# Output projection and second feed-forward matrix of the second layer: high weights times high and low inputs in one 512-column product

## The chip, the cores and the metric

The kernel runs on one NeuronCore of a Trainium2 chip. Its engines are TensorE (PE), VectorE (DVE), ScalarE (ACT), GpSimd (POOL), and the queue SP, which here only starts DMAs. Every engine runs its own list of instructions in order; they meet through semaphores. The metric is the device time of one execution in microseconds, the median of several.

## The reference, cut to what matters

Two layers of a diffusion transformer over 256 latent tokens and 256 context tokens of width 1024. The second layer computes the context only as far as its keys and values are needed, so from its merge on it works on 256 columns (`LAT`), where the first layer works on 512 (`T`).

```
x = x + g1 * (merged @ w_out[l])                              # output projection
h = rms_norm(x) * norm2_g * (1 + sc2) + sh2
x = x + g2 * (square(relu(h @ w_ff1[l])) @ w_ff2[l])          # w_ff1 1024x4096, w_ff2 4096x1024
```

All of it is float32.

## The kernel before, in words

Activations lie transposed: features on the 128 partitions, tokens along the free axis. A float32 product is made from three products of a shorter format (`F32R`): weights and inputs are each split into a high part, which is the rounded value, and a low part, which is the rest. For each of the contraction's 128-row steps `k` the PE runs high weights x high inputs, high weights x low inputs and low weights x high inputs, all into one PSUM bank. I call these three matmuls a triple. They stand in `parted` (L531 to L533) for the projections and in `ff_multiply` (L1075 to L1077) for the feed-forward part. In the second layer each of the three has 256 columns.

The output projection (`("wo", l, m)`) has 8 output tiles m with 8 triples each. Its weights come in four blocks of 256 columns, two tiles to a block. ACT makes the high part of a block in two halves (`part_high`, L1340, or `split_high`, L1381, for feed-forward blocks) and DVE the low part (`part_low`, L1804, or `split_low`, L1830).

The second feed-forward matrix (`("f2", l, b, half)`) has 8 tiles b in two halves of the hidden width, with 16 triples for each tile and half. That is 256 triples. The first one has 256 triples too, 32 of them in `ff_first` (L1090 to L1095) and 224 in `ff_multiply`. One feed-forward block f is 16 triples of either kind.

After each finished tile DVE adds it to the residual stream (`residual`, L2287): `X = ps * gate + X`, one scalar_tensor_tensor from PSUM. In the output projection ACT then squares the tile (`square`, L1266, the last one L1262), DVE sums the squares (`sum_square`, L1791), and PE reduces them over the partitions (`norm_sum`, L667 and L670). ACT takes ln and exp (L1291, L1293), DVE and ACT make the normalised input (L1761, L1306, L1780), and `ff_first` begins.

The order on ACT around the output projection is written out by hand in `norm`: high part of block 1, squares 0 and 1, high part of block 2, squares 2 and 3, high part of block 3, square 4, `split_high(0)`, squares 5 and 6, `split_high(1)`, square 7. The order on DVE is: low part of block 1, residuals 0 and 1, low part of block 2, residual 2, sum, residual 3, sum, low part of block 3, residual 4, sum, `split_low(0)`, residual 5, sum, residual 6, sum of square 5, sum of square 6, residual 7, `split_low(1)`, and then the norm.

Weights arrive by DMA in a ring of three slots. A bank of PSUM is free again when its residual is done; six banks take turns.

Of the kernel before, what the change touches and what calls it, by code (L numbers as in the profile page):

```python
# [14 lines left out]
ALU = mybir.AluOpType  # L15
# [7 lines left out]
P = 128  # L23
D = 1024
KD = D // P
LAT = 256
T = 512
# [126 lines left out]
def ff_block(l, f):  # L154

    half, i = divmod(f, 2 * KD)
    return ("ff1", l, KD * half + i) if i < KD else ("ff2", l, i - KD, half)

def ff_product(l, f, j=1):  # L160

    kind, _, b, *half = ff_block(l, f)
    return ("f1", l, 2 * b + j) if kind == "ff1" else ("f2", l, b, half[0])
# [45 lines left out]
def build(nc, io, reached):  # L209

    with ExitStack() as ctx:
# [5 lines left out]
        def signal(name):  # L217
            signals[name] = Signal(ctx.enter_context(nc.semaphore(name)), reached.get(name, {}))
            return signals[name]
# [24 lines left out]
        with ExitStack() as shared:  # L244
            H, OUT, ACC, arena, X, ring = [shared.enter_context(nc.sbuf_tensor(name, [P, units * T], F32))
                                  for name, units in (("H", KD), ("OUT", 4), ("ACC", KD), ("arena", 45), ("X", KD),
                                                      ("ring", SLOTS * SLOT // T))]
        parts = ctx.enter_context(nc.sbuf_tensor("parts", [P, (3 * KD + 4 + 45 + SLOTS * SLOT // T) * T], F32R))
        X = X[:, :].rearrange("p (k t) -> p k t", k=KD)
# [5 lines left out]
        def unit(i, n=1):  # L255
            return arena[:, i * T:(i + n) * T]
# [14 lines left out]
        modv = modt[:, :].rearrange("p (l m s) -> p l m s", l=2, m=48)  # L271
# [19 lines left out]
        def ff_parts(l, f):  # L291

            if f == 2:
                a = 73 * T + (place[ff_block(l, f)] % SLOTS) * SLOT
                return whi[0], parts[:, a:a + 2048]
            return W_PARTS[f % 2]
# [8 lines left out]
        MG_W = part(58, 1)[:, 0:256].rearrange("p (k c) -> p k c", k=KD)  # L305
        XR = unit(0, KD).rearrange("p (k t) -> p k t", k=KD)

        def high_of(part):

            return HQ_HI if part == ("in", "hq") else whi[PARTED.index(part) % 2]  # L310

        def low_of(l, part):

            a = 73 * T + (place[part_key(l, part)] % SLOTS) * SLOT
            return parts[:, a:a + SLOT]
# [10 lines left out]
        for n, L in enumerate([1, 2, 4, 8, 16, 32, 64, 128]):  # L326
            w = 4 * (T // L)
# [78 lines left out]
        s_x = signal("residual")  # L406
# [61 lines left out]
        def read(eng, name):  # L468

            eng.wait_ge(*product.at(name))  # L470
            return bank_of(name)

        def freed(name, sig, event):

            new_frees[name] = (sig, event)
# [13 lines left out]
        def _(pe):  # L489
# [3 lines left out]
            def bank(name, fixed=None):  # L493

                b = ROTATING + fixed if fixed is not None else turn[0] % ROTATING
                turn[0] += fixed is None
                before = holder.get(b)
                if before is not None and frees:
                    sig, event = frees[before]
                    pe.wait_ge(*signals[sig].at(event))  # L500
                holder[b] = name
                new_banks[name] = b
                return PS[b]

            def dense(name, w, cols, rhs, kt, n, m=P):
# [4 lines left out]
                                     start=(k == 0), stop=(k == kt - 1))  # L510
                last.then_inc(*product.up(name))

            def split(l, part):

                kind, c = part[0], 256
                if kind == "in":
                    a, b = IN_COLS[part[1]]
                    c = b - a
                return [w[:, 0:KD * c].rearrange("p (k c) -> p k c", k=KD) for w in (high_of(part), low_of(l, part))]

            def parted(key, l, part, j, x_hi, x_lo, n, first=None, m=P):

                w_hi, w_lo = split(l, part)
                ps = bank(key)
                c = slice(j * P, j * P + m)
                for k in range(KD):
                    if j == 0 and k % 4 == 0:
                        pe.wait_ge(*s_ml.at(("w", l, part, k // 4)))
                    if first:
                        pe.wait_ge(*s_ml.at((first, l, k)))  # L530
                    pe.matmul(ps[0:m, 0:n], w_hi[:, k, c], x_hi[:, k, 0:n], start=(k == 0), stop=False)  # L531
                    pe.matmul(ps[0:m, 0:n], w_hi[:, k, c], x_lo[:, k, 0:n], start=False, stop=False)  # L532
                    last = pe.matmul(ps[0:m, 0:n], w_lo[:, k, c], x_hi[:, k, 0:n], start=False, stop=(k == KD - 1))  # L533
                last.then_inc(*product.up(key))

            def value_step(l, name, j, k, ps):
# [522 lines left out]
            def ff_multiply(l, f):  # L1059

                nt = T if l == 0 else LAT
                kind, _, b, *half = ff_block(l, f)
                kt, width = (KD, 256) if kind == "ff1" else (16, P)
                w_hi, w_lo = [w.rearrange("p (k c) -> p k c", k=kt) for w in ff_parts(l, f)]
                x_hi, x_lo = (H_HI, H_LO) if kind == "ff1" else (HID_HI, HID_LO)
                for j in range(width // P):
                    key = ff_product(l, f, j)
                    ps = bank(key)
                    c = slice(j * P, (j + 1) * P)
                    for k in range(kt):  # L1070
                        if j == 0 and k % (kt // 2) == 0:
                            pe.wait_ge(*s_wlo.at((l, f, k // (kt // 2))))
                        if f % (2 * KD) == KD:
                            pe.wait_ge(*s_f2.at(("hid", l, 16 * half[0] + k)))
                        pe.matmul(ps[:, 0:nt], w_hi[:, k, c], x_hi[:, k, 0:nt], start=(k == 0), stop=False)  # L1075
                        pe.matmul(ps[:, 0:nt], w_hi[:, k, c], x_lo[:, k, 0:nt], start=False, stop=False)  # L1076
                        last = pe.matmul(ps[:, 0:nt], w_lo[:, k, c], x_hi[:, k, 0:nt], start=False, stop=(k == kt - 1))  # L1077
                    last.then_inc(*product.up(key))

            def ff_first(l):  # L1080
# [19 lines left out]
            for l in range(DEPTH):  # L1100
                nt = T if l == 0 else LAT
# [76 lines left out]
                for f in range(1, FF_STEPS):  # L1178
                    if f > 1:
                        ff_multiply(l, f)  # L1180
                    if f - 1 in FF_PACKS and l == 0:
                        modulation_columns(FF_PACKS[f - 1])
                    for key in extra(l, "ff", f - 1) if f else []:
                        modulation(key)
# [65 lines left out]
        def _(act):  # L1250
# [79 lines left out]
            def part_high(l, part):  # L1330

                before = before_part(l, part) if part in PARTED else None
                if before:
                    act.wait_ge(*product.at(before))
                raw = weights(act, part_key(l, part))
                hi = high_of(part)
                a, b = IN_COLS[part[1]] if part[0] == "in" else (0, 256)
                h = KD * (b - a) // 2
                for x in range(2):
                    act.activation(hi[:, h * x:h * (x + 1)], raw[:, h * x:h * (x + 1)], ACT.Copy)\  # L1340
                        .then_inc(*s_mh.up(("w", l, part, x)))
# [398 lines left out]
        def _(dve):  # L1740
# [53 lines left out]
            def part_low(l, part):  # L1794

                i = place[part_key(l, part)]
                raw = ring[:, (i % SLOTS) * SLOT:(i % SLOTS + 1) * SLOT]
                hi, lo = high_of(part), low_of(l, part)
                a, b = IN_COLS[part[1]] if part[0] == "in" else (0, 256)
                h = KD * (b - a) // 2  # L1800
                for x in range(2):
                    c = slice(h * x, h * (x + 1))
                    dve.wait_ge(*s_mh.at(("w", l, part, x)))
                    dve.tensor_tensor(lo[:, c], raw[:, c], hi[:, c], ALU.subtract).then_inc(*s_ml.up(("w", l, part, x)))  # L1804
# [471 lines left out]
            def residual(l, product_key, event):  # L2276

                nt = T if l == 0 else LAT
                _, _, w, m = event
                ps = read(dve, product_key)  # L2280
                freed(product_key, "residual", event)
                x = X if w else XR
                for s in range(nt // LAT):
                    a = slice(s * LAT, (s + 1) * LAT)
                    if s and m == KD - 1 and event[0] == "x":
                        last.then_inc(*s_x.up(("first", *event[1:])))
                    last = dve.scalar_tensor_tensor(out=X[:, m, a], in0=ps[:, a],  # L2287
                                                    scalar=modv[:, l, 16 + 24 * w + m, s:s + 1], in1=x[:, m, a],
                                                    op0=ALU.mult, op1=ALU.add)
                last.then_inc(*s_x.up(event))  # L2290
# [18 lines left out]
            for l in range(DEPTH):  # L2309
                nt = T if l == 0 else LAT  # L2310
# [325 lines left out]
```

## Time and profile before

| what | value |
|---|---|
| median of 3 runs | 1652.9 us |
| the three runs | 1651.52, 1653.56, 1652.9 us |
| span of the profiled execution | 1651.1 us |
| PE busy | 1575.7 us, 95% |
| DVE busy | 782.3 us, 47% |
| ACT busy | 637.9 us, 39% |
| mean granted TensorE clock | 0.986 |

The span runs from the first to the last instruction of one profiled execution on the one core. The profile lists the time of that execution only as this span, so it is set beside the median of the runs above. Matmuls overlap in the records, and a matmul's listed duration is longer than the distance to the next one; the distance between starts is what counts. PE busy at 95% says that PE hardly ever stands still, not that it runs at its peak.

### The profile page before, as it was taken

What the parts mean: (1) busy time and instruction counts of PE and PEld (TensorE: products, weight loads), DVE (VectorE), ACT (ScalarE), POOL (GpSimd) and SP (SyncE); (2) the same over time, 40 slices, a digit from 0 to 9 for tenths busy, and PEclk for the clock granted to TensorE, in tenths of its full rate; (3) what the DMA queues carried; (4) which work ended last, traced back from release to release, by engine and by line L of the source; (5) the groups of instructions that cost most, each with busy time, mean ns of one, the idle gap of its engine ahead of it and who ended that gap; (6) DMA issues with size and microseconds to landing.
All of it is one profiled execution on the core that took longest, in us unless ns stands there. A gap on an engine that the chain in (4) does not pass through costs nothing.

```text
span 1651.1 us, 24820 instructions
## 1 busy us (share of the span) xinstructions
PE 1575.7 (95%) x10540; PEld 1276.4 (77%) x10540; DVE 782.3 (47%) x1225; ACT 637.9 (39%) x959; POOL 201.6 (12%) x172
## 2 busy tenths in 40 slices
PE   5999999999999999899999999999999999999998
PEld 3888776765567777677777777688888768999998
DVE  4386236643633235532222323568367564565553
ACT  5623233262443233332113322452344555465452
POOL 0000002232001120121002200000004301112130
PEclk9999999999999999999999999999999999999999
DMA  8231323222131243254353534332231324455452
GB/s 355 103 105 53 134 90 115 76 76 91 37 115 58 90 160 117 84 196 190 133 198 129 193 139 180 101 128 80 84 144 60 119 94 147 141 187 197 179 182 100
DMA packets 36446, 212.83 MB, mean 129 GB/s; under 512 B 3888, under 2 KB 7344, under 8 KB 12656
## 3 DMA queue, kind: packets, MB, share of 16 engines
q1 hardware_dynamic: 36336, 211.24, 34.6%
q8 instruction: 84, 1.38, 0.3%
q14 instruction: 26, 0.21, 0.0%
HBM read 209.13 MB, written 2.10 MB: 128 GB/s over the span
## 4 chain that ended last, share of the span: by engine, by line
PE 88%; DVE 5%; DMA 3%; ACT 2%; issue 1%; SPq 0%; DVEq 0%; ACTq 0%
PE ps L1075 10%; PE ps L1076 10%; PE ps L1077 10%; PE ps L531 10%; PE ps L533 9%; PE ps L532 9%; PE ps L509 5%; PE ps L586 3%; PE ps L712 2%; PE ps L905 2%; PE ps L542 1%; DMA arena<-in_w_mod 1%; PE ps L543 1%; PE ps L544 1%; PE ps L1020 1%
## 5 line engine op out<-in xcount | busy, mean ns | idle before, releaser
L531 PE MATMUL ps<-parts,whi 128*128 128x512 f32 (+1 forms) x928 | 331.4, 357 | 13.2 <-issue 3.8
L533 PE MATMUL ps<-parts 128*128 128x512 f32 (+1 forms) x960 | 329.8, 343 | 0.0
L1077 PE MATMUL ps<-parts 128*128 128x512 f32 (+1 forms) x960 | 323.2, 337 | 0.0
L532 PE MATMUL ps<-parts,whi 128*128 128x512 f32 (+1 forms) x928 | 318.7, 343 | 0.0
L1075 PE MATMUL ps<-parts 128*128 128x512 f32 (+1 forms) x928 | 315.3, 340 | 0.0
L1076 PE MATMUL ps<-parts 128*128 128x512 f32 (+1 forms) x928 | 312.6, 337 | 0.0
L1830 DVE TENSOR_TENSOR parts<-ring,parts 128x1024 fp32r<-128x1024 f32 x124 | 147.6, 1232 | 248.8 <-ACT parts L1381 248.8
L1381 ACT ACTIVATE parts<-ring 128x1024 fp32r<-128x1024 f32 x124 | 124.4, 1050 | 266.1 <-PE ps L1077 254.6
L1804 DVE TENSOR_TENSOR parts<-ring,whi 128x1024 fp32r<-128x1024 f32 (+1 forms) x136 | 162.4, 1236 | 113.8 <-ACT whi L1340 113.7
L531 PEld LDWEIGHTS ps<-parts,whi 128*128 128x128 f32 x928 | 175.3, 189 | 49.1 <-issue 27.3
L533 PEld LDWEIGHTS ps<-parts 128*128 128x128 f32 x960 | 181.2, 189 | 23.1
L1075 PEld LDWEIGHTS ps<-parts 128*128 128x128 f32 x928 | 176.5, 190 | 28.6 <-issue 11.1
L1077 PEld LDWEIGHTS ps<-parts 128*128 128x128 f32 x960 | 182.5, 190 | 19.1
L532 PEld LDWEIGHTS ps<-parts,whi 128*128 128x128 f32 x928 | 175.4, 189 | 22.4 <-issue 1.4
L1076 PEld LDWEIGHTS ps<-parts 128*128 128x128 f32 x928 | 176.5, 190 | 17.4
L1340 ACT ACTIVATE whi<-ring 128x1024 fp32r<-128x1024 f32 (+1 forms) x136 | 134.8, 1043 | 80.6 <-DMA ring<-in_w_in 35.0
L2444 POOL TENSOR_TENSOR SG<-RS 128x512 f32<-128x512 f32 (+1 forms) x64 | 78.8, 1239 | 436.7 <-ACT RS L1391 436.5
L1493 ACT ACTIVATE SG<-ps 128x512 f32<-128x512 f32 (+1 forms) x64 | 31.1, 488 | 180.9 <-PE ps L533 180.8
L2454 POOL TENSOR_TENSOR arena<-arena,tb 128x512 f32<-128x512 f32 x24 | 27.7, 1168 | 595.2 <-ACT arena L1534 595.0
L509 PE MATMUL ps<-OUT,ring 128*128 128x512 f32 (+1 forms) x256 | 93.0, 485 | 1.0 <-DVE RS L2101 1.0
L2434 POOL TENSOR_TENSOR ACC<-ACC,SG 128x512 f32<-128x512 f32 (+1 forms) x48 | 52.2, 1089 | 334.0 <-DVE SG L2042 334.0
L2042 DVE SCALAR_TENSOR_TENSOR SG<-SG,ps 128x512 f32<-128x512 f32 (+1 forms) x48 | 26.5, 553 | 114.2 <-PE ps L509 110.5
(270 smaller groups left out, 1997.4 us busy)
## 6 DMA issues: line engine op xcount, KB each, us to landing
ring<-in_w_ff SPq DMA_DIRECT2D x64, 1024.0 KB, 4.6
ring<-in_w_in SPq DMA_DIRECT2D x60, 1024.0 KB, 4.9
ring<-in_w_mod SPq DMA_DIRECT2D x40, 1024.0 KB, 4.7
arena<-in_w_mod SPq DMA_DIRECT2D x8, 1024.0 KB, 21.0
ring<-in_w_branch SPq DMA_DIRECT2D x32, 256.0 KB, 5.2
ring<-in_w_out SPq DMA_DIRECT2D x8, 1024.0 KB, 4.9
arena<-in_tables_rt SPq DMA_DIRECT2D x2, 1280.0 KB, 7.6
X<-in_x SPq DMA_DIRECT2D x2, 1024.0 KB, 8.9
```

The lines of the kernel that those rows point to most:

```text
L509: last = pe.matmul(ps[0:m, 0:n], w[:, k, cols:cols + m], rhs[:, k, 0:n], start=(k == 0), stop=(k == kt - 1))
L531: pe.matmul(ps[0:m, 0:n], w_hi[:, k, c], x_hi[:, k, 0:n], start=(k == 0), stop=False)
L532: pe.matmul(ps[0:m, 0:n], w_hi[:, k, c], x_lo[:, k, 0:n], start=False, stop=False)
L533: last = pe.matmul(ps[0:m, 0:n], w_lo[:, k, c], x_hi[:, k, 0:n], start=False, stop=(k == KD - 1))
L1075: pe.matmul(ps[:, 0:nt], w_hi[:, k, c], x_hi[:, k, 0:nt], start=(k == 0), stop=False)
L1076: pe.matmul(ps[:, 0:nt], w_hi[:, k, c], x_lo[:, k, 0:nt], start=False, stop=False)
L1077: last = pe.matmul(ps[:, 0:nt], w_lo[:, k, c], x_hi[:, k, 0:nt], start=False, stop=(k == kt - 1))
L1340: act.activation(hi[:, h * x:h * (x + 1)], raw[:, h * x:h * (x + 1)], ACT.Copy)\
L1381: act.activation(ff_parts(l, f)[0][:, a], raw[:, a], ACT.Copy).then_inc(*s_whi.up((l, f, x)))
L1804: dve.tensor_tensor(lo[:, c], raw[:, c], hi[:, c], ALU.subtract).then_inc(*s_ml.up(("w", l, part, x)))
L1830: dve.tensor_tensor(lo[:, a], raw[:, a], hi[:, a], ALU.subtract).then_inc(*s_wlo.up((l, f, x)))
L2444: pool.tensor_tensor(SG[:, m % 3, 0:nt], r, r, ALU.mult).then_inc(*s_fp.up(("sq", l, m)))
```

## The change

```diff
+        def joined(first, second):
+
+            step = second.offset - first.offset
+            return bass.AP(first.tensor, first.offset, [list(first.ap[0]), [step, 2], [1, LAT]])

+            def three(ps, m, n, w_hi, w_lo, x_hi, x_lo, first, final, halves=False):
+
+                if halves:
+                    pe.matmul(ps[0:m, :].rearrange("p (x t) -> p x t", x=2), w_hi, joined(x_hi, x_lo),
+                              start=first, stop=final)
+                else:
+                    pe.matmul(ps[0:m, 0:n], w_hi, x_hi, start=first, stop=False)
+                    pe.matmul(ps[0:m, 0:n], w_hi, x_lo, start=False, stop=False)
+                return pe.matmul(ps[0:m, 0:n], w_lo, x_hi, start=False, stop=final, skip_group_check=halves)

@@ parted
-                    pe.matmul(ps[0:m, 0:n], w_hi[:, k, c], x_hi[:, k, 0:n], start=(k == 0), stop=False)
-                    pe.matmul(ps[0:m, 0:n], w_hi[:, k, c], x_lo[:, k, 0:n], start=False, stop=False)
-                    last = pe.matmul(ps[0:m, 0:n], w_lo[:, k, c], x_hi[:, k, 0:n], start=False, stop=(k == KD - 1))
+                    last = three(ps, m, n, w_hi[:, k, c], w_lo[:, k, c], x_hi[:, k, 0:n], x_lo[:, k, 0:n],
+                                 k == 0, k == KD - 1, key[0] == "wo" and n == LAT)

@@ ff_multiply
-                        pe.matmul(ps[:, 0:nt], w_hi[:, k, c], x_hi[:, k, 0:nt], start=(k == 0), stop=False)
-                        pe.matmul(ps[:, 0:nt], w_hi[:, k, c], x_lo[:, k, 0:nt], start=False, stop=False)
-                        last = pe.matmul(ps[:, 0:nt], w_lo[:, k, c], x_hi[:, k, 0:nt], start=False, stop=(k == kt - 1))
+                        last = three(ps, P, nt, w_hi[:, k, c], w_lo[:, k, c], x_hi[:, k, 0:nt], x_lo[:, k, 0:nt],
+                                     k == 0, k == kt - 1, kind == "ff2" and nt == LAT)

@@ residual
+                if l:
+                    gain = modv[:, l, 16 + 24 * w + m, 0:1]
+                    part = ("low", *event)
+                    dve.scalar_tensor_tensor(out=X[:, m, 0:LAT], in0=ps[:, LAT:T], scalar=gain, in1=x[:, m, 0:LAT],
+                                             op0=ALU.mult, op1=ALU.add).then_inc(*s_x.up(part))
+                    dve.wait_ge(*s_x.at(part))
+                    dve.scalar_tensor_tensor(out=X[:, m, 0:LAT], in0=ps[:, 0:LAT], scalar=gain, in1=X[:, m, 0:LAT],
+                                             op0=ALU.mult, op1=ALU.add).then_inc(*s_x.up(event))
+                    return
```

## Rows read from the trace of the kernel before

**Rows 1.** The page: busy time, share of the span and count of PE's instructions.
```profile
PE 1575.7 (95%) x10540; PEld 1276.4 (77%) x10540; DVE 782.3 (47%) x1225; ACT 637.9 (39%) x959; POOL 201.6 (12%) x172
```
**Rows 2.** Timeline of ACT, second feed-forward matrix: start us, us, instruction [idle before].
```profile
1518.64 2.01 ACT L1381 ACTIVATE parts<-ring 128x1024 fp32r<-128x1024 f32 x2 [3.75 <-PE ps L1077]
1524.40 2.01 ACT L1381 ACTIVATE parts<-ring 128x1024 fp32r<-128x1024 f32 x2 [3.75 <-PE ps L1077]
```
**Rows 3.** Timeline of ACT during the second layer's output projection.
```profile
1439.87 1.99 ACT L1340 ACTIVATE whi<-ring 128x1024 fp32r<-128x1024 f32 x2
...
1444.79 1.99 ACT L1340 ACTIVATE whi<-ring 128x1024 fp32r<-128x1024 f32 x2
...
1448.98 1.99 ACT L1381 ACTIVATE parts<-ring 128x1024 fp32r<-128x1024 f32 x2
...
1453.58 0.42 ACT L1266 ACTIVATE ACC<-X 128x256 f32<-128x256 f32 x1 [0.31 <-DVE X L2287]
1454.08 2.01 ACT L1381 ACTIVATE parts<-ring 128x1024 fp32r<-128x1024 f32 x2
1455.99 0.40 ACT L1262 ACTIVATE ACC<-X 128x256 f32<-128x256 f32 x1
```
**Rows 4.** Timeline of DVE in the same stretch.
```profile
1443.23 0.48 DVE L2287 SCALAR_TENSOR_TENSOR X<-ps,modt,arena 128x256 f32<-128x256 f32 x1
...
1443.96 0.48 DVE L2287 SCALAR_TENSOR_TENSOR X<-ps,modt,arena 128x256 f32<-128x256 f32 x1
...
1455.29 0.48 DVE L2287 SCALAR_TENSOR_TENSOR X<-ps,modt,arena 128x256 f32<-128x256 f32 x1 [0.84 <-PE ps L533]
```
**Rows 5.** Timeline of PE: last step of tile 0, end of the projection, start of the next stage.
```profile
1434.48 0.39 PE L531 MATMUL ps<-parts,whi 128*128 128x256 f32 x1
...
1455.09 0.60 PE L667 MATMUL ps<-ACC,tf 128*128 128x256 f32 x2
1456.44 0.70 PE L670 MATMUL ps<-ACC,tf 128*128 128x256 f32 x2 [0.76 <-ACT ACC L1262]
1459.41 0.55 PE L1090 MATMUL ps<-parts 128*128 128x256 f32 x1 [2.27 <-ACT parts L1306]
```
**Rows 6.** The chain that ended last, one piece: start us, us, what.
```profile
1449.52 4.54 DMA ring<-in_w_ff
```
**Rows 7.** The chain that ended last, and SP's timeline: the kernel's end.
```profile
1645.43 0.48 DVE X L2287
...
1645.94 0.59 SPq L1245 DMA_DIRECT2D out<-X  x1
```
**Rows 8.** Timeline of PE in the first layer's feed-forward part.
```profile
802.11 0.39 PE L1075 MATMUL ps<-parts 128*128 128x512 f32 x1
...
805.96 0.39 PE L1077 MATMUL ps<-parts 128*128 128x512 f32 x1
```
**Rows 9.** Groups by shape: L1020 reads its operand in one piece, L1008 in two.
```profile
L1020 PE MATMUL ps<-arena 96*128 96x512 f32 x32 | 15.7, 612 | 0.0
...
L1008 PE MATMUL ps<-arena,tf 96*96 96x512 f32 x16 | 7.7, 602 | 0.0
```
**Rows 10.** Timeline of DVE: three instructions, the third waits for the second.
```profile
1346.43 0.69 DVE L2257 TENSOR_TENSOR arena<-ps,arena 96x512 f32<-96x512 f32 x1 [0.47 <-PE ps L1008]
1347.04 0.68 DVE L2260 TENSOR_TENSOR arena<-arena 96x512 f32<-96x512 f32 x1
1347.75 0.69 DVE L2263 TENSOR_TENSOR arena<-arena 96x512 f32<-96x512 f32 x1
```
**Rows 11.** Busy time by window: window, its length, busy us of PE, PEld, DVE, ACT, POOL, granted clock, DMA share, GB/s.
```profile
1462.00:1463.00 1.00, 1.00 (x8) 1.00 (x8) 1.00 (x4) 0.71 (x2) 0.00 (x0) 0.74 1.02 434
```
**Rows 12.** Timeline of PE: a restart after a longer pause, in the first layer.
```profile
368.07 0.77 PE L531 MATMUL ps<-parts,whi 128*128 128x512 f32 x1 [3.37 <-DVE SG L2042]
...
373.33 0.56 PE L531 MATMUL ps<-parts,whi 128*128 128x512 f32 x1
373.73 0.40 PE L532 MATMUL ps<-parts,whi 128*128 128x512 f32 x1
```

## Prediction

> **What bounds the kernel now.** I read the page first: PE is busy for 95% of the span [rows 1], so a shorter PE list is worth something wherever nothing else ends later. The share is an average, so I went to the two stages that change.
>
> In the second feed-forward matrix the timeline of ACT shows a steady beat. Each weight split starts 5.76 us after the last, released by PE, and ACT had been idle for 3.75 us [rows 2]. One beat is 16 triples, so a 256-column matmul takes 5.76/48 = 0.1200 us. PE alone bounds this stage.
>
> The output projection is another case. The reader is to see in ACT's timeline that the high parts start at 1439.87, 1444.79 and 1448.98, and that each comes just after a square [rows 3]. The square waits for a residual, and the residual stands on DVE behind the low part of the block before, which waits for ACT's high part. So ACT and DVE run a loop of their own, high part, low part, residual, square, next high part, and it doesn't wait for PE: tiles 2 and 3 are added at 1443.23 and 1443.96 [rows 4], while PE, at 2.88 us a tile back from its end at 1455.09 [rows 5], had finished tile 2 at 1440.7 and tile 3 at 1443.6. The last splits are the end of this loop. Square 6 starts at 1453.58, the high part of block 1 of the feed-forward weights at 1454.08, and square 7 only behind that, at 1455.99 [rows 3], although residual 7 was done at 1455.77 [rows 4]. The norm and the next stage's first matmul at 1459.41 hang on square 7 [rows 5]. The chain of waits goes the same way, with one difference: it enters the loop through the DMA that lands at 1454.06 [rows 6]; square 6 with ACT's pitch of 0.32 would have let the split start at 1453.90. The loop thus has a slack of only 0.16 to 0.18 us against that DMA.
>
> The end is PE, one residual at 1645.43 and the output's DMA at 1645.94 [rows 7].
>
> **The change part by part.**
>
> *The joined matmul.* In the first layer 17 distances between 512-column matmuls take 805.96 - 802.11 = 3.85 us, 0.2265 us each [rows 8]. At 2.4 GHz 512 columns take 0.2133 and 256 take 0.1067, so both widths carry the same 0.013 us on top. A triple falls from 3 x 0.1200 = 0.360 to 0.2265 + 0.1200 = 0.3465 us, which is 0.0135 less, with one weight load fewer. The trace has no `F32R` operand in two pieces. The nearest rows are a float32 matmul with such an operand, 0.602 us on the mean, and one with an operand in one piece, 0.612 [rows 9]: no penalty. Bounds for the joined one: 0.2133 (nothing but its columns) and 0.240 (two of 256, no gain). I take 0.2265.
>
> By the Trainium skill, TensorE: Matmul & The Clock Gate, section "Wait — 56ns, not 53.3ns?", a warm matmul carries some 2.5 ns beyond its columns. By that rule 256 triples would give back only 0.6 us. The distances above show 13 ns at both widths, so the trace disagrees for this format.
>
> *Second feed-forward matrix.* 256 x 0.0135 = -3.46 us, all on the path by rows 2. DVE gets a second instruction of 0.48 there in every beat, and ACT and DVE have over 2 us to spare in each.
>
> *Output projection on PE.* Tile 0 is held at its last step until 1434.48 by the low part of the merged input [rows 5], so it gains next to nothing. Tiles 1 to 7 gain 8 x 0.0135 = 0.108 each, 0.75 us in all. I cost this at nothing, since PE isn't what square 7 waits for.
>
> *The residual in two steps.* The second instruction waits for the first. The nearest rows: without a wait DVE starts the next one 0.61 us after a 0.69 us instruction (1347.04 - 1346.43); with a wait on the one before, 0.71 us after one of 0.68, so 0.03 us after its end [rows 10]. For the residual: 0.48 + 0.03 = 0.51 us later, both for X and for everything behind it on DVE. The lower bound is 0.40, the distance with no wait. I take 0.51.
>
> The Trainium skill, VectorE: DVE Perf Modes, section "The DRAIN you can't avoid", says that a semaphore between two chained instructions costs nothing extra. By it each would cost 0.40, and seven of them 0.8 us less in the sum below. The trace disagrees by the 0.10 us between the two distances.
>
> *What the loop makes of it.* Residuals 0 and 1 stand before the high part of block 2, 2 and 3 before that of block 3, 4 before `split_high(0)`, 5 and 6 before `split_high(1)`. That is 7 x 0.51 = 3.57 us, less the slack of 0.18, so 3.39 us: `split_high(1)` starts at 1457.47 and square 7 at 1459.38. Residual 7 is on DVE at about 1457.9 and ends by 1459.0, so it is hidden behind the split. PE notices on the way: block 3's first low half comes at about 1449.1, tile 6 could start at 1448.8, so PE waits some 0.35 us, off the path. PE ends the projection at about 1454.7 and then stands still.
>
> *The clock.* Before, PE paused for 2.27 us and restarted at 1459.41 [rows 5], at half clock (1.2 GHz): in the window from 1462 to 1463 the mean is 0.74, so full clock is back at about 1462.5, 3.1 us after the restart [rows 11]. Now PE is idle from 1454.7 until the sums of squares at 1458.0, so I expect the last of them (0.70 us at full clock, [rows 5]) at half clock: 0.43 us more on the path for its 4 passes of 256 columns. After a longer pause, 3.37 us, the trace shows a restart at 368.07 and full clock from about 373.4, 5.3 us later [rows 12]. Half of the time between 3.1 and 5.3 is lost, 0 to 1.1 us; I take 0.9, near the row with the longer pause. Both together: +1.33, bounds 0 and 1.6.
>
> *The end.* One more instruction after the last matmul: +0.51 [rows 7, 10].
>
> *Sum.* +3.39 (loop) + 1.33 (clock) - 3.46 (feed-forward) + 0.51 (end) = +1.77 us against the execution of 1651.1 us. The median of the runs is 1652.9, 1.8 above that span, and the same difference applies to both kernels. So 1654.7 us.
>
> **The rivals.**
>
> *The loop doesn't slip.* If DVE's second instruction finds cover that I don't see, or the loop had slack at each turn, only the PE terms remain: -3.46 + 0.51 = -2.95, and another 0.16 if the loop now follows an earlier DMA. 1649.8 us. For it: PE is the engine at 95%. Against it: square 7 starts behind the split and not behind residual 7 [rows 3, 4].
>
> *The operand in two pieces costs more.* If the joined matmul takes 0.240 us, the gain of 3.46 is gone and the loop, clock and end remain: +5.2, 1658.1 us. This is the case on the other side. It decides from 0.2325 us on, where the sum passes +3.3. For it: no row has this format with two pieces. Against it: [rows 9].
>
> *A small constant in each matmul.* If the cost beyond the columns were not that of each matmul, the joined one would take 0.2375 (two times 0.1200 less 0.0025) and the sum would be +1.77 + 256 x 0.011 = +4.6, 1657.5 us. Against it stands the distance in rows 8. It is the rule of the Trainium skill's TensorE page, cited above, that would lead there.
>
> *The clock falls deeper.* If PE stays at half clock through a whole further restart as long as that of rows 12, another 2.6 us is lost, 1657.3 us. For it: PE now pauses three times in a row. Against it: each restart in the trace is over within 5.3 us.
>
> **How the numbers follow.** I take 0.2% (3.3 us) as what can be told from no change. Forecast, the loop slips and the rest follows: 0.64, its own range 1652.7 to 1656.6, of which 0.57 lies within 3.3 us and 0.07 above. Loop without slip: 0.17, of which 0.07 faster by more than 0.2% and 0.10 the same. Two pieces cost more: 0.09, slower. Small constant: 0.03, slower. Clock deeper: 0.05, slower. The last 0.02 is spread over other things, half faster and half the same. That gives faster 0.08, same 0.68, slower 0.24. The range of 1650.6 to 1657.3 leaves out the far case of two pieces and most of the case without slip, 0.2 together.
>
> **What would show it.** Right: beats of 16 x 0.3465 = 5.54 us in place of 5.76; residual pairs 0.51 us apart; square 7 near 1459.4 and the first matmul of `ff_first` near 1463.2 with PE idle for some 3 us before the sums; full clock 4 to 5 us after; the last beats of the kernel end on two residual instructions. Wrong: beats of 5.76 or more (the operand), high parts of blocks 2 and 3 at their old times (the loop), or `ff_first` no later than 1460.

## The result and the profile after

Over 22 runs of each kernel the changed kernel takes 1655.62 us (1653.33 to 1660.8) and the kernel before 1652.61 (1650.59 to 1657.46). The ratio is 1.002, 95% interval 1.0012 to 1.0027: slower by 3.0 us. The interval doesn't contain 1, but the difference is inside the 0.2% (3.3 us) that the prediction counts as no change. The profiled execution has a span of 1652.9 us, and its time was 1654.69.

The page of the changed kernel has 320 matmuls fewer than [rows 1], and PE is no less busy:
```profile
PE 1578.1 (95%) x10220; PEld 1262.4 (76%) x10220; DVE 793.8 (48%) x1249; ACT 637.8 (39%) x959; POOL 201.6 (12%) x172
```
ACT's timeline during the second layer's output projection, which answers to [rows 3] (start us, us, engine, line, instruction, shapes, idle before; `...` marks lines left out):
```profile
1433.09 1.28 ACT L1285 ACT_TABLE_LOAD   x1
...
1440.02 1.99 ACT L1353 ACTIVATE whi<-ring 128x1024 fp32r<-128x1024 f32 x2
...
1445.98 2.00 ACT L1353 ACTIVATE whi<-ring 128x1024 fp32r<-128x1024 f32 x2
...
1450.69 2.00 ACT L1394 ACTIVATE parts<-ring 128x1024 fp32r<-128x1024 f32 x2
...
1456.64 1.99 ACT L1394 ACTIVATE parts<-ring 128x1024 fp32r<-128x1024 f32 x2
1458.53 0.40 ACT L1275 ACTIVATE ACC<-X 128x256 f32<-128x256 f32 x1
```
The loop starts behind an activation table load. In the trace before the load is this line:
```profile
1433.98 1.28 ACT L1272 ACT_TABLE_LOAD   x1
```
Here it begins 0.89 us earlier, although no instruction of ACT or DVE ahead of it was changed. Equal work ahead of the load takes a different time in each execution, by up to some us in the traces below, so I count from this load on. By that count the two high parts of `part_high` are 1.04 and 2.08 us late, the two splits 2.60 and 3.45, and square 7 is 3.43 us late.

DVE's timeline shows where the 0.51 us forecast for each residual comes from. It answers to [rows 4]; L2299 and L2302 are the two steps of a residual:
```profile
1443.37 0.48 DVE L2299 SCALAR_TENSOR_TENSOR X<-ps,modt,arena 128x256 f32<-128x256 f32 x1
1443.89 0.48 DVE L2302 SCALAR_TENSOR_TENSOR X<-ps,modt,X 128x256 f32<-128x256 f32 x1
1444.29 0.42 DVE L1804 TENSOR_TENSOR ACC<-ACC 128x256 f32<-128x256 f32 x1
1444.63 0.48 DVE L2299 SCALAR_TENSOR_TENSOR X<-ps,modt,arena 128x256 f32<-128x256 f32 x1
```
The two starts are 0.52 us apart (0.51 for residual 3), and residual 3 begins 1.26 us after residual 2, where it was 0.73.

PE's timeline, in answer to [rows 5]. PE stands still three times: 3.12, 0.98 and 2.30 us, the idle times in brackets. The last sum of squares (L684) takes 1.22 us in place of 0.70:
```profile
1453.94 0.28 PE L526 MATMUL ps<-parts 128*128 128x256 f32 x1
1457.34 0.67 PE L681 MATMUL ps<-ACC,tf 128*128 128x256 f32 x2 [3.12 <-DVE ACC L1804]
1458.99 1.22 PE L684 MATMUL ps<-ACC,tf 128*128 128x256 f32 x2 [0.98 <-ACT ACC L1275]
1462.51 0.55 PE L1103 MATMUL ps<-parts 128*128 128x256 f32 x1 [2.30 <-ACT parts L1319]
```
The projection's matmuls end no later than the old ones did. Its last one starts 20.85 us after the load, where before the next step of PE, the first sum of squares, comes right behind the last one at 1455.09, 21.11 us after the load. So PE, or a bank of PSUM that is held longer, isn't what delays square 7.

Windows of PE's busy time (window, length, busy us and count, granted clock, DMA share, GB/s), in answer to [rows 11]:
```profile
1460.00:1463.00 3.00, 0.70 (x3) 0.50 0.80 254
1463.00:1466.00 3.00, 3.00 (x19) 0.62 0.48 202
1466.00:1469.00 3.00, 3.00 (x28) 1.00 0.00 0
```
The granted clock is 0.50 (1.2 GHz) until about 1465.3, 2.8 us after the restart.

In the second feed-forward matrix ACT's splits again come at a steady beat, in answer to [rows 2]:
```profile
1527.04 2.01 ACT L1394 ACTIVATE parts<-ring 128x1024 fp32r<-128x1024 f32 x2 [3.64 <-PE ps L526]
1532.69 2.02 ACT L1394 ACTIVATE parts<-ring 128x1024 fp32r<-128x1024 f32 x2 [3.64 <-PE ps L526]
```
5.65 us for 16 triples. I call what is left of a triple, one matmul of 512 columns and one of 256, a pair. A pair takes 0.3533 us (127 distances in a row), not the 0.3465 forecast: 6.8 ns of the expected 13.5 ns are missing. PE's timeline there, whose 512-column starts (L521) are 0.35, 0.35 and 0.36 apart in turn:
```profile
1529.67 0.40 PE L521 MATMUL ps<-parts 128*128 128x512 f32 x1
1529.90 0.28 PE L526 MATMUL ps<-parts 128*128 128x256 f32 x1
1530.02 0.40 PE L521 MATMUL ps<-parts 128*128 128x512 f32 x1
1530.25 0.28 PE L526 MATMUL ps<-parts 128*128 128x256 f32 x1
1530.37 0.40 PE L521 MATMUL ps<-parts 128*128 128x512 f32 x1
1530.61 0.28 PE L526 MATMUL ps<-parts 128*128 128x256 f32 x1
1530.73 0.40 PE L521 MATMUL ps<-parts 128*128 128x512 f32 x1
```
The end, in answer to [rows 7]:
```profile
1646.68 0.48 DVE L2299 SCALAR_TENSOR_TENSOR X<-ps,modt,X 128x256 f32<-128x256 f32 x1 [4.66 <-PE ps L526]
1647.20 0.48 DVE L2302 SCALAR_TENSOR_TENSOR X<-ps,modt,X 128x256 f32<-128x256 f32 x1
1647.72 0.61 SPq L1258 DMA_DIRECT2D out<-X  x1
```

### The profile page after: what moved, and what is told of

Its sections match the earlier page's. It is cut to its first block, busy times and chain, and to the rows that moved or that the text cites. A ratio compares the mean times of both kernels' runs of the same rounds, so it can differ in the third digit from the quotient of the medians.

```text
span 1652.9 us, 24204 instructions
## 1 busy us (share of the span) xinstructions
PE 1578.1 (95%) x10220; PEld 1262.4 (76%) x10220; DVE 793.8 (48%) x1249; ACT 637.8 (39%) x959; POOL 201.6 (12%) x172
## 3 DMA queue, kind: packets, MB, share of 16 engines
q8 instruction: 81, 1.33, 0.3%
## 4 chain that ended last, share of the span: by engine, by line
PE 88%; DVE 6%; ACT 3%; DMA 2%; issue 2%; SPq 0%; POOL 0%; DVEq 0%; ACTq 0%
PE ps L526 19%; PE ps L524 18%; PE ps L525 17%; PE ps L514 5%; PE ps L521 4%; PE ps L600 3%; PE ps L726 2%; PE ps L919 2%; PE ps L556 2%; PE ps L557 1%; PE ps L558 1%; PE ps L1034 1%; PE ps L656 1%; DVE parts L1817 1%; PE ps L663 1%
## 5 line engine op out<-in xcount | busy, mean ns | idle before, releaser
L526 PE MATMUL ps<-parts 128*128 128x512 f32 (+1 forms) x1920 | 652.9, 340 | 0.0
L526 PEld LDWEIGHTS ps<-parts 128*128 128x128 f32 x1920 | 363.9, 190 | 42.1
L524 PE MATMUL ps<-parts,whi 128*128 128x512 f32 (+1 forms) x896 | 324.8, 363 | 13.1 <-issue 3.8
L525 PE MATMUL ps<-parts,whi 128*128 128x512 f32 (+1 forms) x896 | 312.3, 349 | 0.0
L524 PE MATMUL ps<-parts 128*128 128x512 f32 (+1 forms) x704 | 253.8, 360 | 0.0
L525 PE MATMUL ps<-parts 128*128 128x512 f32 (+1 forms) x704 | 250.8, 356 | 0.0
L524 PEld LDWEIGHTS ps<-parts,whi 128*128 128x128 f32 x896 | 170.0, 190 | 49.8 <-issue 27.6
L525 PEld LDWEIGHTS ps<-parts,whi 128*128 128x128 f32 x896 | 170.4, 190 | 22.8 <-issue 1.4
L524 PEld LDWEIGHTS ps<-parts 128*128 128x128 f32 x704 | 133.3, 189 | 29.6 <-issue 11.5
L525 PEld LDWEIGHTS ps<-parts 128*128 128x128 f32 x704 | 133.4, 190 | 18.1
L521 PE MATMUL ps<-parts 128*128 128x512 f32 x256 | 90.5, 399 | 0.0
L1851 DVE TENSOR_TENSOR parts<-SG,parts 128x512 fp32r<-128x512 f32 (+1 forms) x64 | 40.5, 653 | 82.6 <-POOL SG L2466 66.2
```

The costliest lines, as they stand in the source:

```text
L521: pe.matmul(ps[0:m, :].rearrange("p (x t) -> p x t", x=2), w_hi, joined(x_hi, x_lo), start=first, stop=final)
L524: pe.matmul(ps[0:m, 0:n], w_hi, x_hi, start=first, stop=False)
L525: pe.matmul(ps[0:m, 0:n], w_hi, x_lo, start=False, stop=False)
L526: return pe.matmul(ps[0:m, 0:n], w_lo, x_hi, start=False, stop=final, skip_group_check=halves)
```

## The experiments

My theory: the loss comes from the slip of the ACT and DVE loop, which the second residual step causes, and PE's part of the change is a gain. The rivals were that the joined matmul or PE's side of the projection costs the time. The table has, for every kernel, the two parts of its own trace from ACT's table load on: until the first matmul of `ff_first`, and from there to the end of the span. The number of runs stands behind each median. Each ratio is against runs of the kernel before that were made beside it, with medians of their own: 1653.13 us for e1, e2, e3 and e6, 1652.65 for e4 and e5, 1653.0 for e7 to e10.

| kernel | load to `ff_first` | `ff_first` to end | median us (runs) | ratio, 95% interval |
|---|---|---|---|---|
| before | 25.43 | 191.69 | 1652.61 (22) | |
| changed | 29.42 | 190.38 | 1655.62 (22) | 1.002, 1.0012 to 1.0027 |
| e1_ff2_only | 25.81 | 190.48 | 1651.96 (11) | 0.9993, 0.9979 to 1.0006 |
| e2_wo_only | 29.39 | 193.02 | 1656.24 (12) | 1.0015, 1.0006 to 1.0023 |
| e3_wo_twice | 29.38 | 193.03 | 1657.76 (12) | 1.0024, 1.0013 to 1.0034 |
| e6_wo_single | 25.34 | 190.61 | 1651.29 (12) | 0.999, 0.998 to 0.9999 |
| e4_one_piece | 29.40 | 190.42 | 1654.83 (12) | 1.0015, 1.0007 to 1.0024 |
| e5_grouped | 29.38 | 191.87 | 1657.38 (12) | 1.002, 1.0008 to 1.0032 |
| e7_best | 25.71 | 190.18 | 1649.76 (11) | 0.998, 0.9972 to 0.9989 |
| e8_fill | 28.88 | 189.15 | 1652.23 (11) | 0.9993, 0.998 to 1.0007 |
| e9_best_fill | 25.62 | 187.68 | 1647.89 (5) | 0.9966, 0.9953 to 0.9979 |
| e10_before_fill | 25.73 | 190.32 | 1651.92 (12) | 0.9997, 0.9984 to 1.0009 |

**One half of the change at a time.** e1_ff2_only has the joined product in the feed-forward matrix alone (here and below, `...` marks where a diff is cut):
```diff
-                                 k == 0, k == KD - 1, key[0] == "wo" and n == LAT)
+                                 k == 0, k == KD - 1, False)
...
-                if l:
+                if l and w:
```

> The joined product in the second feed-forward matrix alone; the second layer's output projection and its residual as before. My theory (DVE's second residual instruction lengthens the loop of ACT and DVE in the projection): square 7 and the first matmul of ff_first stay at their old distance, beats of 5.65 us, so -1.7 +0.5 = -1.2 us against the kernel before, 1651.4. Rival (the slip comes from PE or from the feed-forward side): about as slow as the changed kernel, 1655.6.

The first matmul of `ff_first` is back near its old distance, 25.81 us where before has 25.43. ACT's timeline explains the 0.38 us: its last split waited for the DMA that brings its weights:
```profile
1453.70 0.42 ACT L1279 ACTIVATE ACC<-X 128x256 f32<-128x256 f32 x1 [0.31 <-DVE X L2309]
1454.59 2.00 ACT L1394 ACTIVATE parts<-ring 128x1024 fp32r<-128x1024 f32 x2 [0.47 <-DMA ring<-in_w_ff]
1456.50 0.40 ACT L1275 ACTIVATE ACC<-X 128x256 f32<-128x256 f32 x1
```
The second part is 1.21 us shorter than before. The median is 1651.96, 1.2 us below the 1653.13 of before in these runs; the interval reaches across no change.

e2_wo_only, the other half:
```diff
-                                     k == 0, k == kt - 1, kind == "ff2" and nt == LAT)
+                                     k == 0, k == kt - 1, False)
...
-                if l:
+                if l and not w:
```

> The joined product in the output projection alone, second feed-forward matrix as before. My theory: square 7 3.4 us later against the loop's start, last sum of squares at half clock, +3.4 +0.5 = +3.9 us, less or more by the clock after the restart: 1656.5, within 1 us. Rival (no slip from the loop): within 0.8 us of before or faster, since PE gains 0.75 us there.

`ff_first` starts 3.96 us late, as in the changed kernel. The interval lies above no change, so this half is slower alone. The median is 3.1 us above the one before. The two halves add up to +1.9 us on the medians where the whole change has +3.0. The intervals, some 2 us to either side for e1, don't tell these apart.

**The slip without a changed matmul, and the matmul without the slip.** e3_wo_twice puts this ahead of the old residual, with all matmuls those of before:
```diff
+                if l and not w:
+                    part = ("low", *event)
+                    dve.scalar_tensor_tensor(out=X[:, m, 0:LAT], in0=ps[:, 0:LAT],
+                                             scalar=modv[:, l, 16 + m, 0:1], in1=x[:, m, 0:LAT],
+                                             op0=ALU.mult, op1=ALU.add).then_inc(*s_x.up(part))
+                    dve.wait_ge(*s_x.at(part))
```

> The kernel before, with the projection's residual of the second layer made twice into the same place with DVE's wait between (same result); no matmul is changed. My theory: the loop slips as in the changed kernel, seven times 0.51 less 0.18, square 7 about 3.4 us later, and the time is +3.4 to +4.5 us. Rival (the slip belongs to the joined matmul or to banks held longer): no change.

29.38 us to `ff_first`, to 0.04 us the figure of the changed kernel, and a median 4.6 us above that of before. DVE's second instruction, with the wait ahead of it, is enough by itself.

e6_wo_single is the counterpart, the changed kernel with the old residual in the projection. It adds only the left half of the bank, so it leaves high weights times low inputs of the projection out of the result; PE's work is that of the changed kernel:
```diff
-                if l:
+                if l and w:
```

> The changed kernel, but in the projection the residual adds only the left half of the bank, in one instruction: high weights times low inputs of the projection is left out of the result. PE's work is that of the changed kernel. My theory: no slip, ff_first starts at its old distance or up to 0.2 us earlier, and the time is that of the variant with the joined product in the feed-forward matrix alone, about 1651.3. Rival (PE's part of the change in the projection costs the time): as slow as the changed kernel, 1655.6.

25.34 us to `ff_first`, although PE and the banks are those of the changed kernel. The last split starts right behind square 6, and in this trace it doesn't wait for a DMA:
```profile
1453.26 2.00 ACT L1394 ACTIVATE parts<-ring 128x1024 fp32r<-128x1024 f32 x2
1455.17 0.40 ACT L1275 ACTIVATE ACC<-X 128x256 f32<-128x256 f32 x1
```
That split comes 20.00 us after the table load (1433.26 here), 0.10 less than before, and `ff_first` 0.09 less. The median is 1.8 us below the one before. These two kernels settle the slip: it is DVE's instruction, and the joined matmul has no part in it.

**Where half of the joined product's gain went.** Two causes came to mind for the missing 6.8 ns of a pair: the operand in two pieces, and the change between 512 and 256 columns at every matmul. e4_one_piece lays the second layer's low part of the hidden values beside the high part, so that the operand is one piece of 512 columns:
```diff
-                x_hi, x_lo = (H_HI, H_LO) if kind == "ff1" else (HID_HI, HID_LO)
+                x_hi, x_lo = (H_HI, H_LO) if kind == "ff1" else (HID_HI, HID_HI[:, :, LAT:T] if l else HID_LO)
...
-                dve.tensor_tensor(HID_LO[:, m % 16, 0:nt], SG[:, m % 3, 0:nt], HID_HI[:, m % 16, 0:nt], ALU.subtract)\
+                dve.tensor_tensor(hid_lo(l, m % 16), SG[:, m % 3, 0:nt], HID_HI[:, m % 16, 0:nt], ALU.subtract)\
```

> The changed kernel, with the low part of the second layer's hidden values in the right half of the high part's unit, so that the joined operand of the second feed-forward matrix lies in one piece of 512 columns. If the operand in two pieces costs the missing 6.8 ns of each pair: beats of 5.55 us and 1.7 us faster than the changed kernel. If the cost comes from the change between 512 and 256 columns: beats stay at 5.65 us and the time stays.

ACT's beat in e4_one_piece is the same 5.65 us:
```profile
1525.79 2.01 ACT L1398 ACTIVATE parts<-ring 128x1024 fp32r<-128x1024 f32 x2 [3.64 <-PE ps L530]
1531.44 2.01 ACT L1398 ACTIVATE parts<-ring 128x1024 fp32r<-128x1024 f32 x2 [3.64 <-PE ps L530]
```
and the second part is 190.42 against 190.38. The two pieces cost nothing here.

e5_grouped keeps the two pieces and changes the order within a tile:
```diff
+                        if kind == "ff2" and nt == LAT:
+                            pe.matmul(ps[:, :].rearrange("p (x t) -> p x t", x=2), w_hi[:, k, c],
+                                      joined(x_hi[:, k, 0:nt], x_lo[:, k, 0:nt]), start=(k == 0), stop=(k == kt - 1))
+                            continue
...
+                    for k in range(kt if kind == "ff2" and nt == LAT else 0):
+                        last = pe.matmul(ps[:, 0:nt], w_lo[:, k, c], x_hi[:, k, 0:nt], start=False, stop=(k == kt - 1),
+                                         skip_group_check=True)
```

> The changed kernel, with all 16 joined products of a tile of the second feed-forward matrix first and its 16 products of low weights behind them; same work, other order. If the change of width at every matmul costs the missing 6.8 ns: beats of 5.55 us and 1.7 us faster than the changed kernel. If the two pieces cost it: 5.65 us and no change.

The beat falls to 5.57 us:
```profile
1525.99 2.01 ACT L1401 ACTIVATE parts<-ring 128x1024 fp32r<-128x1024 f32 x2 [3.56 <-PE ps L1096]
1531.56 2.01 ACT L1401 ACTIVATE parts<-ring 128x1024 fp32r<-128x1024 f32 x2 [3.56 <-PE ps L1096]
```
So in this stage the order in turn costs (5.65 - 5.57)/16 = 5 of the 6.8 ns a pair against the sorted order. A change of width doesn't always cost this, though. In e6_wo_single's projection the widths alternate too, and tile 7 runs from its second to its eighth joined matmul like this:
```profile
1451.31 0.40 PE L521 MATMUL ps<-parts,whi 128*128 128x512 f32 x1
...
1453.39 0.40 PE L521 MATMUL ps<-parts,whi 128*128 128x512 f32 x1
```
Six distances in 2.08 us are 0.347 us a pair, the forecast rate. Tiles 2 to 7 of that trace all run so. What makes the whole second feed-forward matrix run at 0.353 stays open.

The time was another matter, and my expectation missed it: the first tile of each half runs into the hidden values, which are still being made, since it asks for all 16 of them within its joined products. PE's timeline shows one of the two pauses:
```profile
1512.40 0.50 PE L1090 MATMUL ps<-parts 128*128 128x512 f32 x1 [1.12 <-DVE parts L1858]
```
Behind this the 16 products of low weights still have to run. The beat of such a tile is 6.97 us. The second part grew by 1.49 us against the changed kernel, so the two tiles cost more than the other 14 brought, and the median is 2.6 us above that of e4_one_piece, which ran beside it.

**A version from these.** e7_best has the old projection, the grouped order in 13 tiles, the changed kernel's order in the first tile of each half, and three matmuls with one residual in the last tile:
```diff
+                        if kind == "ff2" and nt == LAT and b and f < FF_STEPS - 1:
...
-                                     k == 0, k == kt - 1, kind == "ff2" and nt == LAT)
+                                     k == 0, k == kt - 1, kind == "ff2" and nt == LAT and not b)
-                if l:
+                if l and w and not (event[0] == "x" and m == KD - 1):
```

> The projection as before. In the second feed-forward matrix 13 tiles with their joined products first and the products of low weights behind (16 x 0.0135 us each off, 2.8 us), the first tile of each half in the changed kernel's order (it waits for the hidden values), the last tile in three matmuls with one residual. By my theory -3.0 us against the kernel before, beats of 5.55 us, no slip in the projection and no longer end. If the earlier gains were only the order of runs, no change.

1649.76 us against 1653.0, 0.998 (0.9972 to 0.9989): 3.2 us faster than before, where 3.0 were expected. Its last instruction on X is a single one again. In its trace the restart at half clock lasted 5.7 us, longer than before's, so its second part understates the gain.

**The clock.** This is the part of my sum that one trace can't settle, since traces of kernels with the same work in this stretch differ in it. The same three windows in e2_wo_only, which restarts at 1462.63:
```profile
1460.00:1463.00 3.00, 0.73 (x3) 0.50 0.82 259
1463.00:1466.00 3.00, 3.00 (x16) 0.50 0.54 229
1466.00:1469.00 3.00, 3.00 (x17) 0.54 0.00 0
```
Full clock only comes at about 1468.7, 6.1 us after the restart, and its second part is 1.33 us longer than before with the same instructions in it. e8_fill fills the pauses of the changed kernel. The product of the added matmuls, the fillers, is read by nobody. There are 12 of them before the first sum of squares, 4 before the last one and 10 before `ff_first`:
```diff
+            def filler(n, c):
+                for i in range(n):
+                    pe.matmul(PS[ROTATING + 1][:, 0:c].rearrange("p (x t) -> p x t", x=2), A_HI[:, 0, 0:P],
+                              A_HI[:, 1:3, 0:LAT], start=True, stop=True)
...
```

> The changed kernel with 26 matmuls whose product nobody reads, in PE's three pauses before ff_first (12, 4 and 10), so that PE doesn't stand still. Theory (the pauses cost the clock, and how much differs between executions): the granted clock stays at 1.0, the last sum of squares back to 0.70 us, ff_first at 0.12 us a matmul from the start; 1.9 us faster than the changed kernel's profile, 1.9 to 3.6 us on the medians, and a narrower spread of the runs. Rival (the clock is not what separates the median from my forecast): no change beyond 0.5 us.

PE's timeline and a window of e8_fill (fillers are L671, sums of squares L687 and L692, `ff_first` begins with L1111):
```profile
1460.63 0.70 PE L692 MATMUL ps<-ACC,tf 128*128 128x256 f32 x2
1460.98 2.67 PE L671 MATMUL ps<-parts 128*128 128x512 f32 x10
1463.61 0.35 PE L1111 MATMUL ps<-parts 128*128 128x256 f32 x1
```
```profile
1463.00:1466.00 3.00, 3.00 (x23) 1.00 0.93 330
```
The clock stays at 1.00, the last sum is back to 0.70, and the parts are 0.54 and 1.23 us shorter than the changed kernel's. So 1.77 us are gained in this trace. The median falls by 3.4 us, from 1655.62 to 1652.23, though with other runs of before beside it. The two differ by more than the trace explains; that other executions of the changed kernel have the longer restart is likely but not shown. The runs spread over 3.6 us here and over 7.5 us in the changed kernel.

e9_best_fill and e10_before_fill put 2 fillers ahead of the last sum and 9 ahead of `ff_first` into e7_best and into the kernel before.

> The 13 grouped tiles and the old projection, with 2 and 9 idle matmuls in the two pauses before ff_first. If both effects add: -3.0 for the grouped order and -1.5 for the half clock of 3.1 us, -4.5 us against the kernel before, 1648.1. If the matmuls in the pauses delay the norm or don't hold the clock: -3.0.

> The kernel before with the same 2 and 9 idle matmuls. Theory: full clock through ff_first, -1.5 us. Rival: the clock falls all the same or the norm is delayed, no change or slower.

e9_best_fill: 1647.89 us, 0.9966 (0.9953 to 0.9979), from five runs: 5.1 us faster than before. It is the fastest kernel here. e10_before_fill is inconclusive on its runs: 1651.92 us, ratio 0.9997 (0.9984 to 1.0009). Its trace has 216.05 us from the load to the end where before has 217.12, so 1.07 us less of the 1.5 expected. The fillers did their part: the granted clock is 1.00 behind the restart, and the second part is 1.37 us shorter. The first part is 0.30 us longer, since the last split waited 0.38 us for the DMA. But the runs spread from 1649.13 to 1657.36, which hides that much, and which shows that fillers don't narrow the spread in every kernel. The load stood at 1439.52 in its trace, 5.5 us later than in before with the same work ahead of it, at a granted clock of 0.96 and 0.95 in the first two stretches of 200 us where before has 0.97 and 0.98. Differences that arise ahead of the change can be as large as this.

## Why the prediction was right, and by which steps

The forecast was 1654.7 us in a range of 1650.6 to 1657.3, with 0.68 on no change that can be told; 1655.62 was measured. Against the execution that the sum starts from, +1.77 was forecast and the spans differ by 1.8. That the two agree so closely is luck: the changed execution had gained 0.89 us ahead of the loop, for no reason in the change. From the table load on the difference is 2.68 us, and the medians differ by 3.0. By terms, from the two traces (the restart's term is half the difference of the two times at half clock, 2.8 and 3.1 us):

| term | forecast | measured |
|---|---|---|
| loop until square 7 | +3.39 | +3.43 |
| last sum of squares and norm at half clock | +0.43 | +0.56 |
| restart of the clock | +0.90 | -0.15 |
| joined product | -3.46 | -1.71 |
| end | +0.51 | +0.52 |
| sum | +1.77 | +2.65 |

**Right: the loop.** It was read out of ACT's and DVE's timelines while PE showed 95%, and e3 and e6 show it from both sides. The 0.51 us for a step and its wait was right at each place.

**Mis-sized: the joined product.** The step "I take 0.2265" took the distance of a 512-column matmul from a stretch with one width only. In the second feed-forward matrix, in turn with matmuls of 256 columns, it costs 0.2333 with the neighbour at 0.1200, and 3.46 us of gain became 1.71. The bounds of 0.2133 and 0.240 held it. The trace before held a warning. The matmul at 802.11, where [rows 8] starts, is the seventh of its tile, which follows matmuls of another shape (L586):
```profile
800.95 0.39 PE L1076 MATMUL ps<-parts 128*128 128x512 f32 x1
```
From this second one to 802.11 five distances take 1.16 us, 0.232 each, at a granted clock of 1.00. I looked for the danger in the two pieces, and there was none.

**Mis-sized: the clock.** I priced the restart at +0.90, near one row with a longer pause, and the two traces have -0.15, below the lower bound of 0. The sign "full clock 4 to 5 us after" failed with it. The last sum and the norm, at +0.56, came out near the forecast. The traces with the slip came back to full clock 2.8, 2.9 and 2.9 us after the restart (changed, e4, e5) and 6.1 us (e2, e3); those without it 3.1, 3.0 and 3.3 (before, e1, e6) and 5.7 (e7). So against the trace before the term is anything from -0.15 to +1.5 us, with the slip or without it, and the pause before doesn't set it alone. That fits the medians, which differ by 0.3 us more than the two traces, but how often each restart is the long one I can't say from one trace a kernel.

**Luck in the sum.** The two mis-sized terms have opposite signs: the joined product brought 1.75 us less than forecast, the clock cost 0.92 less. At the measured 0.2333 the joined matmul is past the 0.2325 from which the prediction itself said that the sum passes +3.3. With the clock as priced the sum would have come to +3.5 (3.39 + 1.33 - 1.71 + 0.51). The medians differ by only 3.0 because the clock's price was too high.

**The rivals.** The loop does slip. The two pieces cost nothing. The small constant is not there: in e5 the grouped matmuls of 256 columns are 0.120 apart, and the joined ones 0.226 from the sixth of a tile on, each with its 13 ns; the first five take 0.234. The deeper fall of the clock exists, in e2, e3 and e7, at 1.3 to 1.5 us rather than 2.6.

## What to carry to other kernels

An engine at 95% of the span says little about a stage in which two other engines feed each other in a fixed order: follow who releases whom through one turn, and price every instruction that is added inside the turn by its full length. PE's saved time is worth what the next consumer can use; here the same change gave about 1.2 us in one stage and cost about 3 in the other, and it paid clearly only with the projection left as it was and the feed-forward products sorted by width. If a distance between instructions is taken from a trace, take it from the same neighbours and over a whole tile; and before counting on a pause being harmless, look what the granted clock does behind it.

## What the runs showed of the hardware

- In the second feed-forward matrix, matmuls of 512 and 256 columns in turn cost some 5 ns more a pair than the same ones sorted by width (beats of 5.65 against 5.57 us for 16 pairs). In the projection both rates occur in turn: in the changed kernel tiles 1, 6 and 7 ran at 0.347 us a pair and tiles 2 to 5 at 0.352 to 0.353, in e6 tiles 2 to 7 at 0.347, with no difference in the code; what sets this was not tried.
- An operand in two pieces of 256 columns, 16 units apart, streams as fast as one of 512 (e4 against the changed kernel, 5.65 us a beat in both).
- DVE starts an instruction that waits for the one before it 0.51 to 0.52 us behind that one's start, and one that doesn't 0.40 us behind (1443.89 to 1444.29 in the changed kernel).
- Matmuls whose product nobody reads, put into PE's pauses, held the granted clock at 1.00 through the restart in e8, e9 and e10. Behind it they were worth 1.23 us in e8's trace, and 1.77 us with the sums of squares; the medians differ by 3.4 us.
- Equal work behind a pause of 2.3 us came back to full clock after 2.8 to 3.3 us in some traces (changed, e4, e5, before, e1, e6) and after 5.7 to 6.1 us in others (e7, e2, e3).
